# Sixteen embedding projections placed in the head of a two-layer decoder step

**Trace summary.** One profiled execution on the slowest core, in us unless ns is written; L12 is line 12 of the kernel. 1 busy time (PEld: TensorE's weight loads), 2 busy tenths in 40 slices (PEclk: granted clock), 3 DMA queues, 4 the chain that ended last, 5 costly groups with the idle time before them and its releaser, 6 DMA issues.

```text
span 1945.4 us, 32093 instructions
## 1 busy us (share of the span) xinstructions
PE 1858.2 (96%) x12727; PEld 1751.5 (90%) x12727; DVE 1099.6 (57%) x1760; ACT 678.0 (35%) x1183; POOL 715.0 (37%) x655
## 2 busy tenths in 40 slices
PE   6999999999999999999989999999999999999995
PEld 5898889988789999999989979989878999999994
DVE  4354666665167456569454556666622764565717
ACT  6223444443123323341252335444411323333203
POOL 3242443342137521225254333343412364212534
PEclk9999999999999999999999999999999899999998
DMA  5413221054713433453043141122465145234622
GB/s 221 163 44 121 89 63 62 31 178 135 268 62 104 139 119 99 142 192 136 28 170 108 45 173 41 51 67 64 143 238 194 29 131 174 88 101 140 240 65 87
DMA packets 109168, 230.77 MB, mean 119 GB/s; under 512 B 13686, under 2 KB 37542, under 8 KB 108364
## 3 DMA queue, kind: packets, MB, share of 16 engines
q1 hardware_dynamic: 73440, 135.43, 21.4%
q10 hardware_dynamic: 35580, 93.30, 13.2%
HBM read 173.44 MB, written 55.70 MB: 118 GB/s over the span
## 4 chain that ended last, share of the span: by engine, by line
PE 77%; DVE 8%; ACT 6%; issue 4%; POOL 3%; DMA 2%; ACTq 1%; DVEq 0%; SPq 0%; POOLq 0%; PEld 0%
PE PS L689 35%; PE PS L720 16%; PE PS L831 5%; PE PS L759 4%; PE PS L667 4%; DVE MX L1913 3%; PE PS L816 3%; DVE PTL L1901 2%; DMA RAW<-in_wstream 2%; ACT PB L1383 2%; PE PS L781 2%; ACT PTH L1174 1%; PE PS L851 1%; PE PS L792 1%; PE PS L875 1%
## 5 line engine op out<-in xcount | busy, mean ns | idle before, releaser
L575 POOL CAST WH<-RAW 128x512 fp32r<-128x512 f32 (+2 forms) x224 | 178.2, 795 | 600.3 <-DMA RAW<-in_wstream 600.3
L577 POOL TENSOR_TENSOR WL<-RAW,WH 128x512 fp32r<-128x512 f32 (+2 forms) x224 | 315.1, 1407 | 18.1
L602 POOL TENSOR_SCALAR PB<-PB,RC 128x128 f32<-128x128 f32 (+7 forms) x128 | 96.0, 750 | 308.9 <-DVE RC L1895 308.9
L637 POOL TENSOR_TENSOR WL<-BLK,WH 128x512 fp32r<-128x512 f32 x48 | 67.6, 1409 | 276.1 <-ACT WH L1174 276.1
L1383 ACT ACTIVATE PB<-PS,NB 128x128 f32<-128x128 f32 (+7 forms) x128 | 95.0, 742 | 158.0 <-DVE NB L1914 157.7
L759 PE MATMUL PS<-XH,WH 128*128 128x344 f32 x384 | 126.4, 329 | 2.2 <-DVE QRAW L1866 1.2
L759 PE MATMUL PS<-XL,WH 128*128 128x344 f32 x384 | 122.6, 319 | 0.0
L759 PE MATMUL PS<-XH,WL 128*128 128x344 f32 x384 | 122.6, 319 | 0.0
L689 PE MATMUL PS<-XH,WH 128*128 128x344 f32 x528 | 116.1, 328 | 1.9 <-ACT SGB L1425 1.2
L689 PE MATMUL PS<-XL,WH 128*128 128x344 f32 x528 | 112.9, 322 | 0.0
L689 PE MATMUL PS<-XH,WL 128*128 128x344 f32 x528 | 112.8, 322 | 0.0
(11 more groups left out here) (334 smaller groups left out, 5114.9 us busy)
## 6 DMA issues: line engine op xcount, KB each, us to landing
RAW<-in_wstream SPq DMA_DIRECT2D x172, 256.0 KB, 2.7
PAGES<-in_pages SPq DMA_DIRECT2D x128, 320.0 KB, 4.9
BLK<-in_wstream SPq DMA_DIRECT2D x64, 256.0 KB, 3.6
spill_p<-PST ACTq DMA_DIRECT2D x16, 516.0 KB, 2.9
spill_x<-MR ACTq DMA_DIRECT2D x16, 516.0 KB, 6.2
spill_g<-FST ACTq DMA_DIRECT2D x48, 172.0 KB, 1.9
MR<-spill_g ACTq DMA_DIRECT2D x16, 516.0 KB, 4.7
spill_u<-PUST ACTq DMA_DIRECT2D x16, 516.0 KB, 3.1
```

The source lines that it names most:

```text
L575: pool.tensor_copy(WH[:, slot, 0:size], RAW[:, slot, 0:size]).then_inc(cast_done, 1)
L577: pool.tensor_tensor(WL[:, slot, 0:size], RAW[:, slot, 0:size], f(WH[:, slot, 0:size]), ALU.subtract).then_inc(w_split[slot], 1)
L602: pool.tensor_scalar(PB[:, n % 2, 0:keys], PB[:, n % 2, 0:keys], RC[:, n:n + 1], 1.0, ALU.mult, ALU.mult).then_inc(nm_done, 1)
```

**Starting point.**

| | us |
|---|---|
| median of 3 runs | 1951.06 (1944.05 to 1955.93) |
| the profiled execution, its own time | 1947.13 |
| its span in the profile | 1945.4 |
| TensorE busy | 1858.2 (96%) |
| VectorE / ScalarE / GpSimd busy | 1099.6 / 678.0 / 715.0 |
| one copy of a projection out of PSUM by ScalarE | 1.03 |

**Task.**

```python
h = layer_norm(x, ln_in_g, ln_in_b)
for i in range(2):
    pv, pg, c_q, c_kv, k_r, ag, mg_pool, mg_attn = split_in(h @ w_in[i])
    ...  # pooling branch, latent attention, gates -> sub
    r = DN_ALPHA * h + sub + sigmoid(h @ ple_gate[i]) * (p[i] @ ple_proj[i])
    h = layer_norm(r, ln_g[i], ln_b[i])
```

**Patch.** All sixteen projections are computed in the head. Three turns stand behind each of the projections 1 to 8, none behind 0 and 9 to 15. VectorE copies the even projections out of PSUM, ScalarE the odd ones. The store area in device memory holds sixteen. Layer 1's per-layer input is loaded and split in the head too. At the boundary only the last part of the LayerNorm's sums (`moments`) stands ahead of the first product.

```diff
-FIRST_TURNS = ((), range(0, 2), range(2, 4), range(4, 8), range(8, 12), range(12, 16), range(16, 20), range(20, 24))
+HEADS = DEPTH * KD
+HEAD_TURNS = [()] + [range(n, n + 3) for n in range(0, 24, 3)] + [()] * 7
 # weight stream: ("proj", m, ...) leaves the per-layer list; SyncE loads all of them first
+            for h in range(RING):
+                projection(h)
             x_load(2)
             x_load(3)
...
+            for h in range(RING, HEADS):
+                projection(h)
 # TensorE
+            for h in range(HEADS):
+                projection(h)
+                for n in HEAD_TURNS[h]:
+                    first_turn(*divmod(n, KD))
             for l in range(DEPTH):
-                if l == 0:
-                    for m in range(KD):
-                        projection(m)
-                        for n in FIRST_TURNS[m]:
-                            first_turn(*divmod(n, KD))
-                else:
-                    for m in range(KD):
-                        projection(m)
-                        if m == 1:
-                            moments(l - 1, 2)
+                if l > 0:
+                    moments(l - 1, 2)
 # ScalarE, head
-            for m in range(KD):
-                projected(0, m)
-                for n in FIRST_TURNS[m]:
+            for h in range(HEADS):
+                if h % 2:
+                    projected(act, h)
+                    act.wait_ge(prj_out[1], 16 * (h // 2) + 1)
+                    copy(thirds(PST[:, 1, :]), bank_set(1)).then_inc(unit_free[1], 1)
+                    projection_out(h - 1)
+                for n in HEAD_TURNS[h]:
                     first_affine(*divmod(n, KD))
-                if m < 6:
-                    norm(0, 4 + m, token_rows, token_rows)
+                if h < 6:
+                    norm(0, 4 + h, token_rows, token_rows)
+                if h == 4:
+                    ple_high(1)
+                if h % 2:
+                    projection_out(h)
 # ScalarE, boundary: the eight projected(l + 1, m) between the steps of the LayerNorm go, as do
 # ple_load(l + 1) and ple_high(l + 1)
-                projected(l + 1, 0)
                 deviation(1)
-                projected(l + 1, 1)
                 means(2)
-                projected(l + 1, 2)
                 high_half(1, 0)
...
 # VectorE, head (first_low, called after each row tile t of the LayerNorm's statistics)
+            def projection_copy(h):
+                projected(dve, h)
+                dve.wait_ge(prj_out[0], 16 * (h // 2) + 1)
+                v.tensor_copy(thirds(PST[:, 0, :]), bank_set(0)).then_inc(unit_free[0], 1)
+                if t == 4:
+                    projection_copy(0)
+                if t == 6:
+                    projection_copy(2)
+                if t == 8:
+                    ple_low(1)
+                    projection_copy(4)
                 if t in (TT, TT + 1, TT + 2):
                     c = t - TT
                     low_half(0, c, 0)
                     low_half(0, c, 1)
+                    for h in ((6, 8), (10, 12), (14,))[c]:
+                        projection_copy(h)
```

More of the change, by code:

```diff
@@ L65 @@
             + [("aup", m) for m in range(KD // 2, KD)])
-SLABS = ([("proj", m, 2, 1, 1) for m in range(KD)]
-         + [("c", n, KD, 2, 1) for n in (*range(KQ, KQ + KC + 1), *range(KQ))]
+HEADS = DEPTH * KD
+HEAD_TURNS = [()] + [range(n, n + 3) for n in range(0, 24, 3)] + [()] * 7
+SLABS = ([("c", n, KD, 2, 1) for n in (*range(KQ, KQ + KC + 1), *range(KQ))]
          + [("ag", n, KD, 2, 1) for n in range(PAIRS)]
@@ L84 @@
 assert UNIT[-1] % 2 == 0
-B_C = KD
+B_C = 0
 B_G, B_V, B_F = B_C + 6, B_C + 10, B_C + 11
@@ L102 @@
 XREADY, TREADY = 10, 9
-LANDED = [0] * (DEPTH * FIRST[-1])
+LANDED = [0] * (HEADS + DEPTH * FIRST[-1])
 COUNTED = [0] * RING
-for piece in range(DEPTH * FIRST[-1]):
-    COUNTED[piece % RING] += not FIRST[B_S] <= piece % FIRST[-1] < FIRST[B_J]
+for piece in range(HEADS + DEPTH * FIRST[-1]):
+    COUNTED[piece % RING] += piece < HEADS or not FIRST[B_S] <= (piece - HEADS) % FIRST[-1] < FIRST[B_J]
     LANDED[piece] = 16 * COUNTED[piece % RING]
@@ L248, in build @@
         RED = at("RED", SMALL + 8320 + 4 * ROW, [P, 2, DEC])
-        PLH = at("PLH", 32 * ROW, [P, 2, T], F32R)
-        PLR, PLL = ([at(f"{n}{l}", j * ROW, [P, 2, T], dt) for l, j in enumerate((30, 14))] for n, dt in (("PLR", F32), ("PLL", F32R)))
+        PLH = [at(f"PLH{l}", j * ROW, [P, 2, T], F32R) for l, j in enumerate((32, 22))]
+        PLR, PLL = ([at(f"{n}{l}", j * ROW, [P, 2, T], dt) for l, j in enumerate((30, 24))] for n, dt in (("PLR", F32), ("PLL", F32R)))
         PRJ, PST = at("PRJ", 13 * ROW, [P, 2, T]), at("PST", 20 * ROW, [P, 2, T])
@@ L257, in build @@
         SPILL_V = nc.dram_tensor("spill_v", (SEQ, 2 * N_HEADS * V_DIM), F32, kind="Internal").ap()
-        SPILL_P = nc.dram_tensor("spill_p", (KD, P, T), F32, kind="Internal").ap()
+        SPILL_P = nc.dram_tensor("spill_p", (HEADS, P, T), F32, kind="Internal").ap()
         SPILL_G = nc.dram_tensor("spill_g", (KD, P, T), F32, kind="Internal").ap()
@@ L369, in q_of, with projected @@
         def q_of(l, s):
-            return l * HALF + UNIT[s] // 2
+            return HEADS // 2 + l * HALF + UNIT[s] // 2
         def piece_of(l, s, j):
-            p = l * FIRST[-1] + FIRST[s] + j % SLABS[s][3]
+            p = HEADS + l * FIRST[-1] + FIRST[s] + j % SLABS[s][3]
             return p % RING, p // RING
         def landed(eng, l, s, j):
-            p = l * FIRST[-1] + FIRST[s] + j
+            p = HEADS + l * FIRST[-1] + FIRST[s] + j
             eng.wait_ge(w_in[p % RING], LANDED[p])
+        def projected(eng, h):
+            eng.wait_ge(w_used[h % RING], h // RING + 2)
         def split_done(eng, l, s, j):
@@ L468, in _, with projection @@
             x_load(1)
-            for m in range(RING):
-                slab(0, m)
+            def projection(h):
+                off = AT["proj"][h % KD]
+                sp.wait_ge(w_used[h % RING], h // RING + 1)
+                sp.dma_start(RAW[:, h % RING, 0:2 * P], wstream[h // KD, :, off:off + 2 * P]).then_inc(w_in[h % RING], 16)
+            for h in range(RING):
+                projection(h)
             x_load(2)
@@ L474, in _ @@
                 sp.dma_start(dst[:], src).then_inc(const_in, 16)
+            for h in range(RING, HEADS):
+                projection(h)
             for l in range(DEPTH):
-                for s in range(RING if l == 0 else 0, B_C + 2):
+                for s in range(B_C + 2):
                     slab(l, s)
@@ L565, in _, with halved @@
             casts = [0]
+            def halved(slot, size):
+                casts[0] += 1
+                pool.tensor_copy(WH[:, slot, 0:size], RAW[:, slot, 0:size]).then_inc(cast_done, 1)
+                pool.wait_ge(cast_done, casts[0])
+                pool.tensor_tensor(WL[:, slot, 0:size], RAW[:, slot, 0:size], f(WH[:, slot, 0:size]),
+                                   ALU.subtract).then_inc(w_split[slot], 1)
             def split(l, s, only=None):
                 for j in range(SLABS[s][3]) if only is None else [only]:
-                    slot, q = piece_of(l, s, j)
-                    size = piece_tiles(s) * P
                     landed(pool, l, s, j)
                     pool.sem_inc(spare, 1)
[L574 to L578, removed]
+                    halved(piece_of(l, s, j)[0], piece_tiles(s) * P)
+            for h in range(HEADS):
+                pool.wait_ge(w_in[h % RING], LANDED[h])
+                pool.sem_inc(spare, 1)
+                halved(h % RING, 2 * P)
             def gain(t):
@@ L909, in first_turn, with projection @@
                 last.then_inc(xt_done, 1)
-            for l in range(DEPTH):
[L913 to L917, removed]
-                if l == 0:
-                    for m in range(KD):
-                        projection(m)
-                        for n in FIRST_TURNS[m]:
-                            first_turn(*divmod(n, KD))
-                else:
-                    for m in range(KD):
-                        projection(m)
-                        if m == 1:
-                            moments(l - 1, 2)
+            def projection(h):
+                if h % KD == 0:
+                    pe.wait_ge(pll_done, h // KD + 1)
+                pe.wait_ge(unit_free[h % 2], h // 2 + 1)
+                pe.wait_ge(w_split[h % RING], h // RING + 1)
+                for k in range(2):
+                    for n, (w, x) in enumerate(((WH, PLH), (WH, PLL), (WL, PLH))):
+                        for c in range(3):
+                            last = nc.tensor.matmul(PS[:, 3 * (h % 2) + c, 0:CH], w[:, h % RING, k * P:(k + 1) * P],
+                                                    x[h // KD][:, k, c * CH:(c + 1) * CH], start=(k == 0 and n == 0),
+                                                    stop=(k == 1 and n == 2))
+                last.then_inc(w_used[h % RING], 1)
+            for h in range(HEADS):
```

(44 more changed lines are left out.)

**After the run.** The edit hardly moved the run time (+0.33%).

The changed kernel takes 1955.90 us (median of 20 executions, 1948.23 to 1964.18) against 1950.14 (1942.76 to 1955.93) for the kernel before: ratio 1.0033, 95% interval 1.0020 to 1.0046, so 4 to 9 us slower. The profiled execution has a span of 1951.4 us.

A forecast was written before the change was run, and what follows sets the result against it. The prediction took TensorE, 96% busy where the change acts, to bound the kernel, so only idle time could change. Plus 15 in the head and minus 19 at the boundary gave minus 4 us: 1947 us, range 1935 to 1958.

The forecast's parts named there:

- plus 15 in the head: Head: the input's first product starts near 76 us, plus 15 instead of plus 22.8, against 61.21 in the kernel before.
- minus 19 at the boundary: Layer boundary: layer 1's first product, paced by the LayerNorm, ends at 1013.5 us instead of 1032.6, minus 19.
- That TensorE bounds the kernel here and that only idle time can change: Where the change acts: TensorE is 96% busy; the moved projections' 22.8 us exist before and after, only idle time changes.
- eight rounds of 4.9 us: Head: each round is a projection of 2.85 us, three turns and the awaited affine; eight from 18.3 give 57.
- seven bare projections: Head, after the eight rounds: seven projections without turns take 20 us, so the first product starts near 76.
- Part of the old stall is filled: Head: moved projections fill part of TensorE's 8.1 us wait for ScalarE's affines, so plus 15 instead of plus 22.8.
- The chain of the LayerNorm by thirds: Boundary: VectorE and ScalarE pace the product by thirds; last third ready near 1006.8 us, its 36 matmuls end at 1012.5.
- The slow side in the forecast: Boundary: all 144 matmuls of the product run at 0.30 us, 20 us are lost, time 1966; slower by over 1%: 0.05.
- the forecast's minus 4: Whole kernel: the sum of head and boundary is minus 4 us, 1947; within 1% has a chance of 0.88.

**Why the prediction was wrong.**

Forecast were 1947 us, no change that counts, from plus 15 in the head and minus 19 at the boundary between the layers. Measured was 0.33% more than the kernel before, about 6 us slower: within the stated range, 1935 to 1958, but the other way. The main cause: the eight projections moved into the head cost 24.15 us there (the input's first product started at 85.36 us instead of 61.21) and gave back only 16.1 at the boundary, where the time from the end of layer 0's last product to the end of the rope unit, the step behind layer 1's first product, went from 66.14 to 50.05. Two placements that the forecast put at nothing account for it: the split of layer 1's per-layer input into its high and low part, which the change puts ahead of a copy that the head's turns depend on (6.2 us), and eight stores that ScalarE issues ahead of the eviction TensorE waits for (5.4 us). With both moved away the head's product started at 79.50 us and the boundary took 44.76; the two stretches together were then 3.1 us shorter than in the kernel before, where they had been 8.1 longer.

- **That TensorE bounds the kernel here and that only idle time can change** was right for the changed kernel. Over head and boundary TensorE was busy 98.45 us before and 98.24 after; its idle time grew from 28.9 to 37.2. As a rule it does not hold: with both placements moved away the idle time was 28.9 again, and the 3.1 us came from the busy time, 95.34, most of them in the head, which ran at a granted clock of 1.00 instead of 0.94.
- **Plus 15 in the head: the term that failed.** It took eight rounds of 4.9 us (a projection, three turns, the affine between them) from 18.3 us on, and seven bare projections of 20 us. The bare ones took 20.03 us, but they began at 64.73 instead of 57. The sum left out the split of layer 1's input, which the diff puts in the middle of the rounds: 1.9 us on ScalarE, then 2.3 on VectorE, then VectorE's copy of projection 4, for which ScalarE waits before its next affine. TensorE stood 5.0 us, and the next 18 matmuls took 4.77 us instead of 2.84. With the split put behind projection 6, and nothing else changed, the bare projections began at 58.75, and the product at 79.14. Two smaller errors are in the same term: its own numbers end at 77.5 (18.3, eight times 4.9, and 20), plus 16 and not plus 15, and without the split the product still came 1.6 us after that.
- **Part of the old stall is filled.** The new order does that: with layer 1's eight projections and their split left out, the product started at 55.60 us against 61.21. But the split took as much away again.
- **Minus 19 at the boundary: right for the product, and the step behind it was not looked at.** The chain of the LayerNorm by thirds was sized well: the product was forecast to end 39.9 us after layer 0's last product (1013.5 less 973.56) and ended 37.6 after it, since the rope unit began 41.44 after it and had waited 3.8. ScalarE's issue of eight stores (7.26 us), hidden before under that same product, which used to begin only when the rows were done, delayed the eviction by 3.8 us, and the rope unit then took 8.61 us instead of 7.09. That turned minus 21 into minus 16.1; with the stores issued two evictions later, and nothing else changed, the rope unit did not wait, took 7.09 us, and the boundary 44.69. The Trainium skill ("DMA: Bandwidth & Descriptors", section "Issuing engines are not separate DMA queues") calls the time to initiate a transfer usually small relative to the transfer itself. For one transfer the trace agrees: an issue took 0.33 to 1.43 us, against a median of 6.5 us for a transfer to land. But eight in a row took 7.26, and they stood ahead of an eviction.
- **The slow side in the forecast,** a whole first product at the slow rate, did not come: its 144 matmuls were spread over pauses of up to 4.7 us, and only some 15 of them, behind the longest pause, followed one another at 0.29 us, the others at 0.16. The way to the slow side was another: work that had been free in its old place.

The sum corrected: head 24.15 instead of 15, boundary 16.1 instead of 19, which is 8.1 slower instead of 4 faster; the interval of the measurement is 4 to 9. That the forecast's minus 4 is near the 3.1 us gained with both placements moved away is in part luck: without them the head costs about 18 instead of 15, and the boundary gives back 21.4 instead of 19, and the two errors cancel.

**What to carry to other kernels.**

When work moves, its helpers move with it: a load, a split or a copy that was free in the old place is costed anew, and one that stands ahead of an eviction or an affine in an engine's queue can be on the path, however short it is. The place that the work leaves needs the same look: what was issued in its shadow (here eight stores) is uncovered. A sum that moves the large term and leaves the helpers out is wrong by what they hold up, which can be more than their own length: here a split of 1.9 and 2.3 us cost 6.2, and eight stores cost 5.4, where the forecast was a gain of 4.

**What the runs showed of the hardware.**

The slow matmuls after a pause make it dearer than its length. After a pause of 5.0 us of TensorE in the head of the changed kernel, 18 matmuls took 4.77 us instead of 2.84, in a stretch (40 to 60 us) whose mean granted clock was 0.83; with the split of layer 1's input moved, and so no such pause, the clock of that stretch was 1.00 and the same 18 took 2.84. After a pause of 3.8 us ahead of the rope unit its 48 matmuls took 8.61 us (granted clock 0.86 from 1032.3 to 1044.7 us); with the eight stores issued later, and no pause there, they took 7.09. The Trainium skill ("TensorE: Matmul & The Clock Gate", section "Part 1: The HAM clock gate") has two levels, 1.2 and 2.4 GHz, the lower one after idle time; the trace agrees in direction: three matmuls of a projection took 1.06 us behind the pause of 5.0 us and 0.63 ahead of it, as the timeline merges them.

Among executions of one kernel the time followed the mean granted clock: in 29 executions the kernel before ran at 0.979 to 0.987 and took 1941 to 1955 us. A difference of 6 us is within the spread of single executions, and is read from the stretches of the trace.
